# Input projection weights of both token blocks loaded once, and the mixer's head put under the computed order

### What does this kernel compute?

```python
def hybrid_mixer(h, w_in, b_in, sinks_a, rel_bias_b, g_grp_a, g_grp_b, w_out, b_out):
    proj = h @ w_in + b_in                       # (B,S,2304)
    qa, ka, va, qb, kb, vb = jnp.split(proj, SPLITS, axis=-1)
    # A: 8 heads on 2 KV heads, own chunk of 64 + 2 chunks back, sinks, ALiBi
    oa = band_attention(qa, ka_band, va_band, bias_a, valid_a, sinks_a)
    # B: 8 heads, own chunk + 8 chunks back, learned relative bias
    ob = band_attention(qb, kb_band, vb_band, bias_b, valid_b, None)
    y = jnp.concatenate([rms_norm(oa, g_grp_a), rms_norm(ob, g_grp_b)], axis=-1)
    return y @ w_out + b_out

def sandwich(x, y_fn, g_pre, g_post, shift, scale, gate, weight):
    h = rms_norm(x, g_pre) * (1.0 + scale[:, None, :]) + shift[:, None, :]
    y = rms_norm(y_fn(h), g_post)
    return x + weight * gate[:, None, :] * y
```

### What does the change do?

All five groups are loaded before the mixer and stay for both blocks: 0, 4 and 1 in the ring, 2 and 3 in rows of `R1` (slots 8 and 10) that are free once the down projection has passed block 0. The fixed head is gone; `Plan` now orders both blocks, with the norm, transpose and modulation of tile 7, and places eight PSUM banks instead of five until the first value product. Its pace constants and its model of some durations are new, and a score is favoured directly behind another score.

```diff
-        for item in (("win", hf, 4, 0), ("win", hf, 3, 0), ("win", hf, 0, 0), ("win", hf, 1, 0), ("win", hf, 2, 0),
-                     ("win", hf, 4, 1), ("win", hf, 3, 1)):
-            add(item)
+        for i, slot in ((0, None), (4, None), (1, None), (2, 8), (3, 10)):
+            add(("win", hf, i), slot)
...
-    PACE = [(14, True, 3, 14, 0.5), (8, False, 3, 14, 0.0)]
+    PACE = [(20, False, 2.5, 18, 0.5, 4), (12, True, 1.5, 20, 0.25, 5)]
...
-            fills = [("proj", i, g, 1) for i in range(3) for g in range(4)] + [("proj", 4, 0, 1)]
-            fills += [("va", 4, 5), ("va", 6, 7)] + [("vb", t) for t in range(4, TPH)]
+            fills = []
+            for tb in range(2):
+                fills += [("proj", 0, g, tb) for g in range(4)] + [("proj", 4, 0, tb)]
+                if tb:
+                    fills += [("va", 4, 5), ("va", 6, 7)]
+                fills += [("proj", i, g, tb) for i in (1, 2) for g in range(4)]
+                if not tb:
+                    fills += [("va", 0, 1), ("vb", 0), ("vb", 1), ("va", 2, 3), ("vb", 2), ("vb", 3)]
+            fills += [("vb", t) for t in range(4, TPH)]
...
+            chain = [("win", 0), ("win", 4), ("win", 1)] + [("gu", g) for g in range(NFIRST + 3)]
...
-                step("pe", f, 1.73, [("landed", item_of[f])] + mods, 3, 1)
                 g, jj, p = f[1:]
+                gone = [last["win", 2]] if g >= 3 else []
+                gone += [last["win", 3]] if g >= 7 else []
+                step("pe", f, 1.73, [("landed", ("gu", g))] + mods + gone, 3, 1)
...
-            pool = {b: 0.0 for b in range(5)}
...
+            pool = {0: 0.0, 1: 0.0, 2: 2.8, 3: 2.8, 4: 0.0, 5: 0.0, 6: 0.0, 7: 0.0}
+            free_at["act"], free_at["dve"] = 3.5, 5.2
...
                 if name in self.fills:
                     k = self.fills.index(name)
+                    if s >= n or k < base[self.pairs[s][0]]:
+                        return (1.5, t)
                     if s < self.first[4]:
-                        due = k < self.early * (s + 1) / self.first[4]
+                        due = k < base[0] + self.early * (s + 1) / self.first[4]
                         return (1.5, t) if due else None if self.held else (3, t)
-                    return (1.5 if k < 13 else self.values, t)
+                    return (self.values, t)
...
+                if name[0] == "score":
+                    if was_score[0]:
+                        return (-2, t)
+                    return (1.45 if name[1] - pvs[0] < self.ahead else 2, t)
...
         def mixer(hf):
             mix = PLAN[hf]
-            proj(hf, 4, 0, 0, 0)
-            for t in range(4):
-                proj_va(hf, t, 1, t * 128)
-            for t in range(4):
-                proj_v(hf, t, VBANK[t])
-            n = 0
-            for i, dst, col, name in TRIO:
-                for g in range(4):
-                    if n == 6:
-                        back(hf, 1, 7, 1, 4, 5)
-                    proj(hf, i, g, 0, (2, 3, 1, 0)[n % 4])
-                    n += 1
             for name in mix.order["pe"]:
...
+            if slot >= 8 and item[0] == "win":
+                w.wait_ge(*at("down", item[1], 0, 3, 1))
...
                     if hf == 0 and t < 5:
                         load()
+                    if t == 4:
+                        load()
+                        load()
```

### What does the profiler show before the change?

How to read it: one execution, slowest core, us unless ns; L and a number is a source line. 1 busy time by engine, 2 the same in 40 slices (tenths; PEclk the granted TensorE clock), 3 DMA queues, 4 the chain that set the end, 5 groups by cost and what they waited for, 6 DMA issues and landing times.

```text
span 1273.6 us, 19733 instructions; the slowest of 8 cores (1264.1 to 1273.6 us)
## 1 busy us (share of the span) xinstructions
PE 1206.7 (95%) x7039; PEld 579.6 (46%) x7171; DVE 567.9 (45%) x1046; ACT 429.0 (34%) x762; POOL 195.4 (15%) x381
## 2 busy tenths in 40 slices
PE   3699999998989999999999999999999999999997
PEld 2344444443455444444444444444455444444443
DVE  3365515852777764422341211144267766511122
ACT  5311111542575443112341111134376744311111
POOL 1001111311122121012220001012012212101000
PEclk9999999998999999999999999999999999999999
DMA  8999998868342569997778664412733155968311
GB/s 208 173 172 173 167 173 160 111 95 138 51 93 55 108 113 170 157 164 204 201 177 156 124 121 83 92 25 42 132 51 68 34 100 103 163 120 149 79 56 61
DMA packets 54264, 153.52 MB, mean 121 GB/s; under 512 B 25578, under 2 KB 30743, under 8 KB 42520
## 3 DMA queue, kind: packets, MB, share of 16 engines
q0 software_dynamic: 25408, 127.41, 57.1%
q1 hardware_dynamic: 28184, 22.73, 7.1%
q10 hardware_dynamic: 576, 2.10, 0.6%
HBM read 257.06 MB, written 8.40 MB: 208 GB/s over the span
## 4 chain that ended last, share of the span: by engine, by line
PE 84%; DMA 5%; DVE 3%; ACT 3%; issue 3%; POOL 1%; ACTq 0%; DVEq 0%; POOLq 0%; SPq 0%
PE psall L656 19%; PE psall L637 18%; PE psall L631 18%; PE psall L775 10%; PE psall L733 6%; PE psall L794 4%; DMA R<-w_ada 4%; PE psall L856 2%; PE psall L747 2%; PE psall L829 1%; DMA HT<-XH 1%; ACT R L1043 1%; DMA RING<-w_in 1%; DVE X L1216 1%; DVE XH L1210 1%
## 5 line engine op out<-in xcount | busy, mean ns | idle before, releaser
L656 PE MATMUL psall<-R 128*128 128x512 bf16 x1380 | 303.2, 379 | 1.5
L637 PE MATMUL psall<-HT,RING 128*128 128x512 bf16 x1050 | 251.3, 379 | 1.1
L631 PE MATMUL psall<-HT,RING 128*128 128x512 bf16 x1047 | 250.9, 379 | 1.2
L1193 DVE TENSOR_TENSOR R<-SG,psall 128x512 bf16<-128x512 f32 x136 | 93.4, 687 | 313.1 <-PE psall L637 294.8
L656 PEld LDWEIGHTS psall<-R 128*128 128x128 bf16 x1408 | 137.8, 98 | 166.0 <-issue 0.3
L963 ACT ACTIVATE SG<-psall 128x512 f32<-128x512 f32 x136 | 81.1, 597 | 362.5 <-PE psall L631 353.4
L637 PEld LDWEIGHTS psall<-HT,RING 128*128 128x128 bf16 x1070 | 104.7, 98 | 126.2
L631 PEld LDWEIGHTS psall<-HT,RING 128*128 128x128 bf16 x1070 | 104.6, 98 | 126.0 <-issue 0.4
L775 PE MATMUL psall<-HT,RING 128*128 128x512 bf16 x618 | 144.3, 379 | 2.0 <-issue 0.5
L1210 DVE TENSOR_TENSOR XH<-psall,GG 128x1024 f32<-128x1024 f32 x32 | 39.2, 1224 | 146.3 <-ACT SG L974 146.3
L733 PE MATMUL psall<-HT,RING 128*128 128x512 bf16 x400 | 95.4, 388 | 7.9 <-DMA RING<-w_in 4.2
(11 more groups left out here) (145 smaller groups left out, 990.7 us busy)
## 6 DMA issues: line engine op xcount, KB each, us to landing
RING<-w_gu POOLq DMA_DIRECT2D x58, 1024.0 KB, 9.5
R<-w_down POOLq DMA_DIRECT2D x44, 512.0 KB, 17.9
RING<-w_in POOLq DMA_DIRECT2D x10, 1024.0 KB, 10.5
R<-w_adat POOLq DMA_DIRECT2D x9, 1024.0 KB, 18.1
out<-X SPq DMA_DIRECT2D x16, 512.0 KB, 2.6
RING<-w_adat POOLq DMA_DIRECT2D x5, 1024.0 KB, 14.1
R<-w_ada POOLq DMA_DIRECT2D x4, 1024.0 KB, 31.6
R<-w_out POOLq DMA_DIRECT2D x4, 1024.0 KB, 21.4
```

Source lines behind the costliest of these rows:

```text
L631: ins = e.matmul(PS[bG][:], lhsT=rb[:, k, jj * 128:(jj + 1) * 128], rhs=HT[:, k, tb * 512:(tb + 1) * 512], start=(k == 0), stop=(k == 7))
L637: ins = e.matmul(PS[bU][:], lhsT=rb[:, k, 256 + jj * 128:256 + (jj + 1) * 128], rhs=HT[:, k, tb * 512:(tb + 1) * 512], start=(k == 0), sto ...
L656: ins = e.matmul(PS[b0 + hh][:], lhsT=AT[:, t // 4, j, (t % 4) * 128:(t % 4 + 1) * 128], rhs=WD[:, j, hh * 512:(hh + 1) * 512], start=(j = ...
L1193: e.tensor_tensor(out=AT[:, tb, g % 11 * 2 + jj, :], in0=SG[:, i % 2, :], in1=PS[(i % 3) * 2 + 1][:], op=ALU.mult).then_inc(*done("mul", h ...
```

### How fast was the old version?

| what | us |
| --- | --- |
| median of 3 runs | 1276.0 (1275.8 to 1276.79) |
| time of the profiled execution | 1275.11 |
| its span, slowest core | 1273.6 (cores: 1264.1 to 1273.6) |
| TensorE busy | 1206.7 (95%) |
| VectorE / ScalarE / GpSimd busy | 567.9 / 429.0 / 195.4 |
| TensorE on the chain that ended last | 84% |
| median time to landing of a 1 MB load of input projection weights | 10.5 |

### What happened to the run time?

Change in run time: +1.5%.

The changed kernel took 1293.9 us (median of 4 runs, 1292.4 to 1297.9) against 1275.9 us before on the same chip: ratio 1.0146, 95% interval 1.012 to 1.0171. It is slower by 18.0 us. The profiled execution took 1292.7 us; its slowest core, core 2, spans 1291.1 us.

What follows compares the result with a forecast made beforehand. TensorE, busy for 95% of the span, was taken to bound the kernel. About 7 us for the weights plus about 11 us of other idle time and filler made some 18 us off: 1258 us, between 1247 and 1268 in 8 of 10 cases.

Steps and rivals of the forecast that it cites:

- the 4.2 and 2.8 us: Second projection group: TensorE's 4.2 us wait for its weights and about 2.8 us of lower clock behind it both go.
- Weights no longer loaded twice: Projection weights: the 1.5 MB of reloads per mixer that vanish were off the path, so no gain was counted.
- some 30 us sooner: Mixers: scores may begin after the first block's query and key groups, some 30 us sooner, so exponentials spread out.
- half of the other waits and of the filler, 11 us: Mixers: about half of the remaining 16 us TensorE idle time and 7 us of 32 filler matmuls won, about 11 us.
- The strongest way to the other side: Computed order: early scores, evacuations behind exponentials, and switches with clock-lowering stops eat the weights' gain: 1279 us; slower: 0.07.

### Why was the prediction wrong?

Main cause: three 1 MB loads of projection weights, issued in a row while the first down projection ended, held up a DMA transpose that was in flight beside them. The transpose took 22.9 us instead of 11.9, VectorE and ScalarE stood at it, and TensorE stopped for 10.7 us at the head of the first mixer. With two of these loads moved behind the down projection, and nothing else changed, the kernel took 1282.0 us, 7.1 us behind the kernel before on the same chip instead of 18.0. With the early loads alone put into the old kernel it took 1282.3 us instead of 1274.9, with a stop of 10.3 us. And with the loads left in place but the transposes of tiles 4 to 6 done by TensorE, the stop was gone, though the time, 1288.3 us, fell by less, as transposes on TensorE have a price of their own.

- **"The change loads all five groups before the mixer, so the 4.2 and 2.8 us go": the step that failed.** The wait for weights did go. But the sum held no term for what the early loads push aside. The trace of before showed the price: a transpose landed in 3.0 us with no load beside it and in 11.9 us beside one 1 MB load. With three it was 22.9 us, more than VectorE could wait without holding up the PSUM banks. In the first 28 us of the mixer TensorE lost 16.5 us, 3.2 of them to the low clock behind two stops. The Trainium skill, "DMA: Bandwidth & Descriptors", section "Issuing engines are not separate DMA queues", says that transfers started by different engines end up on the same 16 DMA engines and interleave. The trace agrees: GpSimd issued the loads and SyncE the transpose, and the transpose was slowed nonetheless.
- **Weights no longer loaded twice, put at nothing as "off the path": right, but only half of the question.** In the trace of before TensorE waits for projection weights once in the span, and not for a group that is loaded twice. But the new plan also issued four pieces of the next down weights, and not two, ahead of a gate/up load, which then took 20.6 us to land instead of 15.5. The core of each pair that is behind waited 6.8 to 8.7 us for gate/up weights; the others 1.0 to 2.6 us. On top of the late loads, issuing these pieces last took 9.5 us off, from 1282.0 to 1272.5 us. The Trainium skill, "HBM Reference", section "Specifications (TRN2)", says that two cores share the bandwidth of one domain. That one core of each pair lags may come of this, but it is not shown: no run here had a core without its partner.
- **Scores "some 30 us sooner", so that exponentials spread out and half of the other waits and of the filler, 11 us, are won: borne out in part.** In the changed kernel the first score began 27.6 us after the down projection's end (278.2 to 305.8), against 42.8 us before: 15 us sooner, as the stops took the rest. The idle time in the middle of the mixers did fall, by 2.7 and 1.9 us, and the matmuls without use went from 32 to 13. But waits that exponentials ended were only 7.0 us of the whole span before, and they were 6.6 us after: 6.8 of them lay in the middle of the mixers before and 3.0 after, and the rest had moved to the heads. And the plan had tile 7's sum ready at 4.0 us when traces show 7.5 to 7.9, so TensorE reached tile 7's transposes early and waited: 8.6 us on the slowest core once the other two losses were out. With that one number set to 8.0 these waits went, the kernel was 9.2 us faster than the kernel before instead of 2.4, and the first score came at 12.3 us, 30 us sooner than before.
- **The strongest way to the other side, 1279 us by late evacuations and by switches between score and projection matmuls: not what made it slower.** That a stop lowers the clock was seen, but the stops came from DMA and from tile 7; waits for evacuations were 2.2 us before and 0.6 us after. Idle time at the projections that no wait ended came to 1.3 us in 7 pieces, and to 1.3 us in 8 before. Late evacuations do show, at 5.1 us on the slowest core, once the other losses are out (the run of 1264.8 us).
- **The sum.** Each time is set against the kernel before on its own chip. The change was 18.0 us slower; with two of the early loads moved behind the down projection 7.1 us slower; with the pieces of down weights issued last as well 2.4 us faster; with tile 7's sum modelled at 8.0 us as well 9.2 us faster (1264.8 against 1274.0). So, taken out in this order, the three gave back 10.9, 9.5 and 6.8 us. What is left is half of the 18 us forecast. Two terms of the other half are seen in that last kernel: waits for exponentials are still 5.8 us on the slowest core, and those for evacuations grew from 2.2 to 5.1 us. The rest was not taken apart.

### What carries over to other kernels?

Before a load is moved earlier, look at which latency-bound transfers are in flight in its new place, and at the engine that waits for them in order: a weight that comes too early can stop more (10.7 us here) than one that comes too late (4.2 us). Spread bulk loads out, and issue first what is needed first, also across queues. Where a program computes an order from a model, check the model's starting times against a trace; one wrong by about 4 us cost 6.8 us here.

### What did the hardware show?

A DMA transpose of 128x1024 bf16 within SBUF landed in 3.0 us alone, in 9.0 to 12.1 us beside one 1 MB load, and in 21.3 to 23.3 us beside three (ranges over the eight cores). After a stop of 10.7 us the granted clock was 0.50, and the next 40 matmuls took 10.75 us instead of 8.80. The same order of loads cost one core of each pair 1.0 to 2.6 us of waiting for gate/up weights and the other 6.8 to 8.7 us.
